# Expert matrices of pairs 4 to 11 loaded in one 4 MiB transfer each, with stored rows in natural order

### What is the reference?

```python
logits = (t @ w_r + b_r)
top_logit, top_e = lax.top_k(logits, 4)
gate = jax.nn.softmax(top_logit, axis=-1)
def expert_block(args):                      # for every expert e of 32
    xb, e = args
    gt = jnp.minimum(xb @ w_g[e] + b_g[e], 7.0)
    up = jnp.clip(xb @ w_u[e] + b_u[e], -7.0, 7.0)
    act = (up + 1.0) * (gt * jax.nn.sigmoid(1.702 * gt))
    return act @ w_d[e] + b_d[e]             # w_g, w_u, w_d: 1024 x 1024 each
out = jax.ops.segment_sum(ys * row_gate, row_tok, ...)
```

### Which lines change?

In loop bodies 2 to 5 (pairs 4 to 11) every expert matrix is one transfer over four slots, eight adjacent rows (32768 bytes) a partition. Each waits until the whole product that last used the slots is read, and a product waits for both its matrices at its first step. Row c of a chunk in these pairs is row 8k+c of the matrix; in the others it is still 512q+4k+r. The rows in `hn` are therefore stored in natural order, and the gather picks columns with a stride of eight or of four elements. The norm gain is also loaded in the new order, and VectorE's clamps write their results in the order of the pair. Slots are numbered so that a matrix begins at a multiple of four; the blocks of the first stage move by two slots. The first pair after the wide ones waits for whole products too.

```diff
+WIDE = range(2, LAST - 1)
+        g2_wide = expo2
         def slot_of(i, j):
             q = CPP * i + j
-            return (FRONT + q // 4 * 4 + q % 2 * 2 + q % 4 // 2) % RING
+            return (q // 4 * 4 + q % 2 * 2 + q % 4 // 2) % RING
+
+        def wide_slot(i, m, e):
+            return (CPP * i + 2 * QUARTERS * m + QUARTERS * e) % RING
+        def wide_rows(a):
+            return a.rearrange("p (k c) -> p c k", c=KC)
-            def fill_unit(p, i, j, src, blocked=False):
-                freed(p, j + 2, blocked)
+            def fill_unit(p, i, j, src, blocked=False, whole=False):
+                freed(p, j // (2 * QUARTERS) * 2 * QUARTERS + 2 * QUARTERS - 1 if whole and j < RING else j + 2, blocked)
+            def load_wide(n, i, pair):
+                for m, name in enumerate(("w_gate", "w_up", "w_down")):
+                    for e in range(2):
+                        slot = wide_slot(i, m, e)
+                        freed(n * 2 + i, 2 * QUARTERS * (m + 1) - 1, False)
+                        sp.dma_start(ring[:, slot:slot + QUARTERS].rearrange("p s r n -> p (s r n)"),
+                                     A[name][0, sp.snap(pair * 2 + e)].rearrange("(p r) n -> p (r n)", r=KC))\
+                          .then_inc(landed[slot // 2], 16)
-            with sp.Fori(1, LAST) as n:
+            with sp.Fori(1, WIDE[0]) as n:
                 for i in range(2):
                     load_pair(n, i, n * 2 + i)
+            with sp.Fori(WIDE[0], WIDE[-1] + 1) as n:
+                for i in range(2):
+                    load_wide(n, i, n * 2 + i)
+            with sp.Fori(WIDE[-1] + 1, LAST) as n:
+                for i in range(2):
+                    load_pair(n, i, n * 2 + i, i == 0)
-                    act.activation(hn[:, t, :].rearrange("p (q r k) -> p q r k", r=NEAR, k=P), in_rows(x[:, t, :]), ACT.Copy,
+                    act.activation(hn[:, t, :], x[:, t, :], ACT.Copy,
                                    scale=rstdb[:, t:t + 1]).then_inc(sem("rows_ready"), 1)
-            def gather():
+            def gather(wide=False):
                 for c in range(KC):
                     for t in range(T):
-                        ins = mm(bank[6 + c // 4][:, c % 4 * P:(c % 4 + 1) * P], hn[:, t, c * P:(c + 1) * P],
-                                 pick[:, t, :], t == 0, t == T - 1)
+                        cols = wide_rows(hn[:, t, :])[:, c, :] if wide else in_rows(hn[:, t, :])[:, c // NEAR, c % NEAR, :]
+                        ins = mm(bank[6 + c // 4][:, c % 4 * P:(c % 4 + 1) * P], cols, pick[:, t, :], t == 0, t == T - 1)
+            def wide_product(n, i, m, b0, lhs, operand, between={}):
+                for k in range(QUARTERS):
+                    if k in between:
+                        between[k]()
+                    if k == 0:
+                        for e in range(2):
+                            j = 2 * QUARTERS * m + QUARTERS * e
+                            pe.wait_ge(landed[wide_slot(i, m, e) // 2], landed_at(n, i, j))
+                    if k % 2 == 0:
+                        operand(k // 2)
+                    for nh in range(NH):
+                        for c in range(ROWS * k, ROWS * (k + 1)):
+                            part(i, m, k, b0, lhs, nh, c, [wide_slot(i, m, e) + k for e in range(2)])
+            def half_rows(a, b, h, wide):
+                if wide:
+                    return a.rearrange("p (c two k) -> p two c k", two=2, c=KC)[:, h], wide_rows(b)
+                return by_row(a, h), in_rows(b)
```

More of the change, by code:

```diff
@@ L189, in slot_of, with landed_at @@
             q = CPP * i + j
-            return (FRONT + q // 4 * 4 + q % 2 * 2 + q % 4 // 2) % RING
-        def landed_at(n, i, j):
+            return (q // 4 * 4 + q % 2 * 2 + q % 4 // 2) % RING
+        def wide_slot(i, m, e):
+            return (CPP * i + 2 * QUARTERS * m + QUARTERS * e) % RING
+        def landed_at(n, i, j, past_wide=False):
             unit = (CPP * i + j) // 4 * 2 + j % 2
-            return 16 * (unit // UNITS + 1) + n * (16 * CPP // UNITS)
+            count = 16 * (unit // UNITS + 1) + n * (16 * CPP // UNITS)
+            return count - len(WIDE) * (16 * CPP // UNITS) if past_wide and unit % 2 else count
         BACK = FRONT - RING + 1
@@ L254, in w_out_half @@
         def w_out_half(s):
-            return ring[:, 2 * s:2 * s + 2].rearrange("p s c n -> p (s c) n")
+            return ring[:, 2 * s + 2:2 * s + 4].rearrange("p s c n -> p (s c) n")
         def front_block(s):
-            return ring[:, 2 * s:2 * s + 2].rearrange("p s c n -> p (s c n)").rearrange("p (c n) -> p c n", c=KC)
+            return ring[:, 2 * s + 2:2 * s + 4].rearrange("p s c n -> p (s c n)").rearrange("p (c n) -> p c n", c=KC)
         def overflowed(eng):
@@ L322, in fill_unit, with load @@
                              src(j, NEAR).rearrange("p r n -> p (r n)")).then_inc(landed[slot // 2], 16)
-            def load(p, i, src, kept=(), by_half=(), blocked=False):
+            def load(p, i, src, kept=(), by_half=(), blocked=False, whole=False):
                 for g in range(0, CPP, 4):
@@ L334, in load @@
                         if len(halves) == 2:
-                            fill_unit(p, i, g + e, src, blocked)
+                            fill_unit(p, i, g + e, src, blocked, whole)
                         for j in halves[:len(halves) % 2]:
@@ L340, in _, with load_pair @@
                 load(i, i, lambda j, rows: chunk(i, j, rows), kept_aside, BY_HALF, i == 0)
-            def load_pair(n, i, pair):
+            def load_wide(n, i, pair):
[6 more added lines that the diff above has]
+                          .then_inc(landed[slot // 2], 16)
+            def load_pair(n, i, pair, whole=False):
                 def src(j, rows):
@@ L347, in src @@
                     return expert_rows(w[0, e], ROWS * (j % (2 * QUARTERS) // 2), rows)
-                load(n * 2 + i, i, src)
+                load(n * 2 + i, i, src, whole=whole)
             def fill_second(p, i, j, src):
@@ L479, in _ @@
             dma(rbias[:], A["router_b"].to_broadcast([P, E]), "rest_in")
+            act.wait_ge(sem("squared"), 1)
+            dma(g2_wide[:], A["norm2_g"][0].rearrange("(p r) -> p r", r=KC), "rest_in")
             for b in range(2):
@@ L516, in _ @@
                 act.activation(sigg[:, t, :], bank[t][:], ACT.Sigmoid).then_inc(sem("g_sig"), 1)
-            act.wait_ge(sem("rest_in"), 96)
+            act.wait_ge(sem("rest_in"), 112)
             for g in range(HEADS):
@@ L717, in _ @@
             tokens_first(4, "g_done", {(0, 1): 5, (0, 3): 6, (0, 5): 7, (0, 7): 8})
-            pe.wait_ge(sem("rest_in"), 96)
+            pe.wait_ge(sem("rest_in"), 112)
             pe.wait_ge(sem("consts_in"), 16)
@@ L798, in gather_tile @@
                 for c in chunks:
-                    ins = mm(bank[6 + c // 4][:, c % 4 * P:(c % 4 + 1) * P], hn[:, t, c * P:(c + 1) * P],
+                    ins = mm(bank[6 + c // 4][:, c % 4 * P:(c % 4 + 1) * P], in_rows(hn[:, t, :])[:, c // NEAR, c % NEAR, :],
                              pick[:, t, :], t == 0 and c % 4 == 0, t == T - 1 and c % 4 == 3)
@@ L879, in spread_gain, with product @@
                        True, True).then_inc(sem("normf_wide"), 1)
-            def product(n, i, m, b0, lhs, operand, between={}, late=False, last=False, steps=range(QUARTERS)):
+            def wide_product(n, i, m, b0, lhs, operand, between={}):
[11 more added lines that the diff above has]
+                            part(i, m, k, b0, lhs, nh, c, [wide_slot(i, m, e) + k for e in range(2)])
+            def product(n, i, m, b0, lhs, operand, between={}, late=False, last=False, steps=range(QUARTERS), past_wide=False):
                 for k in steps:
@@ L895, in product @@
                             continue
-                        pe.wait_ge(landed[slot_of(i, j + e) // 2], landed_at(n, i, j + e))
+                        pe.wait_ge(landed[slot_of(i, j + e) // 2], landed_at(n, i, j + e, past_wide))
                         if CPP * i + j + e in kept_aside:
@@ L911, in product, with part @@
                         part(i, m, k, b0, lhs, nh, c)
-            def part(i, m, k, b0, lhs, nh, c):
+            def part(i, m, k, b0, lhs, nh, c, slots=None):
                 j = 2 * QUARTERS * m + 2 * k
+                slots = slots or [slot_of(i, j + e) for e in range(2)]
                 for e in range(2):
@@ L918, in part @@
                     ins = mm(bank[b0 + nh][r, :], lhs[:, c, r],
-                             ring[:, slot_of(i, j + e), c % ROWS, nh * HALF:(nh + 1) * HALF],
+                             ring[:, slots[e], c % ROWS, nh * HALF:(nh + 1) * HALF],
                              m == 2 and c == 0, c == KC - 1)
@@ L935, in x_of @@
                     add_x(t, 1, True, False)
-                product(n, i, 2, 4, actT, operand, {1: lambda: x_of(0), 2: lambda: x_of(1)}, True, True, (0, 1, 2))
```

(83 more changed lines are left out.)

### Where does the old version spend its time?

The page is one execution under the profiler, slowest core; times in us unless marked ns, Lnnn a source line. Parts: engine busy times, 40 slices in busy tenths (PEclk is TensorE's granted clock), DMA queues, the critical chain, the costliest instruction groups (busy, mean ns, idle before and its releaser), DMA issues.

```text
span 1049.0 us, 12066 instructions
## 1 busy us (share of the span) xinstructions
PE 978.2 (93%) x4948; PEld 424.5 (40%) x4948; DVE 252.5 (24%) x495; ACT 105.3 (10%) x163; POOL 17.6 (2%) x26
## 2 busy tenths in 40 slices
PE   9999999999999898898989898997979898999987
PEld 8675534343434242434324242433324242434322
DVE  1564432212222122213112122212112122213111
ACT  2432210001000000001000000001000100001001
POOL 1000010100000000000000000000000000000001
PEclk9999999999999999999999999999999999999999
DMA  9972799999999999999999999999999999999995
GB/s 315 403 315 93 276 355 418 409 428 428 428 428 429 430 426 427 429 428 430 429 430 427 429 427 427 430 429 430 429 427 428 428 428 430 429 422 423 422 419 225
DMA packets 47085, 421.19 MB, mean 402 GB/s; under 512 B 7377, under 2 KB 10321, under 8 KB 19282
## 3 DMA queue, kind: packets, MB, share of 16 engines
q1 hardware_dynamic: 40816, 413.94, 94.2%
q10 hardware_dynamic: 6242, 6.85, 2.1%
HBM read 419.73 MB, written 1.05 MB: 401 GB/s over the span
## 4 chain that ended last, share of the span: by engine, by line
issue 81%; PE 18%; POOL 0%; DVE 0%; ACT 0%; POOLq 0%
PE bank L614 18%; POOL ring L247 0%; POOL work L450 0%; DVE work L1060 0%; PE bank L628 0%; POOL work L424 0%; PE bank L756 0%; ACT work L606 0%; DVE x L1192 0%; ACT work L575 0%; POOL rstdc L446 0%; POOLq L80 0%; PE bank L987 0%; PE bank L975 0%; DVE work L1228 0%
## 5 line engine op out<-in xcount | busy, mean ns | idle before, releaser
L614 PE MATMUL bank<-ring,work 128*64 128x512 f32 (+1 forms) x3202 | 748.3, 602 | 60.7 <-DMA ring<-in_w_up 41.7
L614 PEld LDWEIGHTS bank<-ring,work 128*64 128x64 f32 (+1 forms) x3202 | 257.1, 141 | 517.6 <-issue 517.2
L614 PE MATMUL bank<-work 128*32 128x32 f32 (+4 forms) x624 | 76.2, 301 | 2.1 <-POOL work L424 1.8
L1321 DVE TENSOR_SCALAR work<-bank 128x512 f32<-128x512 f32 x32 | 22.1, 692 | 210.3 <-PE bank L614 210.3
L1357 DVE COPY work<-bank 128x512 f32<-128x512 f32 x15 | 10.4, 692 | 237.6 <-PE bank L614 237.6
L614 PEld LDWEIGHTS bank<-work,hn 128*128 128x128 f32 x512 | 58.8, 192 | 12.8 <-issue 12.6
L614 PE MATMUL bank<-work,hn 128*128 128x128 f32 x512 | 62.6, 279 | 0.1
L614 PEld LDWEIGHTS bank<-work 128*32 128x32 f32 (+3 forms) x624 | 38.0, 141 | 43.4 <-issue 40.9
L1344 DVE TENSOR_SCALAR work<-bank 128x512 f32<-128x512 f32 x32 | 22.1, 692 | 94.6 <-PE bank L614 94.6
L1363 DVE TENSOR_TENSOR x<-bank,x 128x512 f32<-128x512 f32 x60 | 41.5, 692 | 11.1 <-PE bank L614 11.0
L614 PE MATMUL bank<-work,ring 128*128 128x256 f32 x192 | 42.2, 380 | 0.0
(11 more groups left out here) (140 smaller groups left out, 235.7 us busy)
## 6 DMA issues: line engine op xcount, KB each, us to landing
ring<-in_w_gate SPq DMA_DIRECT2D x56, 2048.0 KB, 26.9
ring<-in_w_up SPq DMA_DIRECT2D x52, 2048.0 KB, 26.4
ring<-in_w_down SPq DMA_DIRECT2D x50, 2048.0 KB, 26.9
ring<-in_w_down SPq DMA_DIRECT2D x22, 1024.0 KB, 10.3
ring<-in_w_up SPq DMA_DIRECT2D x22, 1024.0 KB, 27.0
ring<-in_w_gate SPq DMA_DIRECT2D x15, 1024.0 KB, 27.1
ring<-in_w_in SPq DMA_DIRECT2D x4, 2048.0 KB, 21.5
ring<-in_w_out SPq DMA_DIRECT2D x2, 2048.0 KB, 21.3
```

Of the source, the lines that this page charges most:

```text
L614: return pe.matmul(o, l, r, start=first, stop=last)
L1321: dve.tensor_scalar(by_row(gt, h), in_rows(bank[h][:]), LIMIT, None, ALU.min)\
```

### What were the times without the change?

| | value |
|---|---|
| median time | 1051.65 us |
| profiled execution: its own time / its span | 1050.95 us / 1049.0 us |
| TensorE busy | 978.2 us (93%) |
| VectorE, ScalarE, GpSimd busy | 252.5, 105.3, 17.6 us |
| main DMA queue | 40816 packets, 413.94 MB, 94.2% of 16 engines |
| HBM read over the span | 401 GB/s |
| median time from issue to landing, 2 MiB weight transfers | 26.4 to 26.9 us |

### What was expected?

The weight stream was taken to bound the kernel from about 200 us to the end. A gain of 4 us, less some 1 us for the coarse ring, gave 1048.5 us, 8 times in 10 between 1045.5 and 1054.5.

### Did it help?

Run time went up by 5.0%.

The changed kernel takes 1104.86 us (median of 4 runs, 1102.87 to 1108.15) against 1051.53 us before: the ratio is 1.0504, 95% interval 1.049 to 1.0518, 53 us slower. The profiled execution took 1105.99 us, its span is 1104.2 us.

The account below looks back on a forecast made before the run.

Parts of the forecast that it names:

- a faster stream: Pairs 4 to 11: 201 MB of weights at 433 GB/s take about 465 us instead of 469, a gain of 4 us.
- the coarse ring: Pairs 4 to 11: products wait for and free whole matrices, costing 0 to 0.3 us a pair, some 1 us in all.
- The rate of the packets: Weight stream: about 12 ns fixed a packet, so 1.210 us for a packet of 32 KiB, or 433 GB/s.
- the price of the strided gather: Gather's strided weight reads: 209 ns against 192, 0.5 us a pair, mostly hidden, and as much before pair 0.
- the margin of the coarse ring: Wide pairs: 17.8 of 19.4 us used, no bubble; 19.5 us with the lower clock, just at the edge.
- the end of the down product: Wide pairs: 14.5, 5.6 and 15.1 us from the up product's start; 15.9 us after the down weights landed.
- the restart of the stream: Weight queue in wide pairs: 1.9 us from issue to landing, taken from a small transfer.
- the lower clock: Up product after a gap of 4 to 5 us: loses 1.7 us, as 8.78 instead of 7.09 after 2.60 us idle.
- The side that the forecast named for a slower end: Low clock all up product or 3 us restart: holes of 1 us or more, 8 to 10 us, 1057 us; slower 0.20.

### Why was the prediction wrong?

**The forecast** was 1048.5 us, 4 us won by a faster stream and about 1 us lost to the coarse ring; measured were 1104.86 us against 1051.53.

**The rate of the packets held, the time that it was to win did not come.** From 8 KiB and 16 KiB packets the forecast estimated a fixed part of 12 ns a packet, 1.210 us for one of 32 KiB and 433 GB/s. In the trace of the changed kernel the median packet of 32 KiB takes 1.213 us, and a stretch of 14 us in which the stream never stops moves 433 GB/s. But the mean over all 6144 of these packets is 1.238 us, as much as two of 16 KiB took before (1.235 us), mostly because the first packets behind a hole take about 2.0 us. The 4 us of gain show in the total of no run.

**The step that failed first was the price of the strided gather:** "The strided weight reads of the gather (209 ns against 192) cost 0.5 us a pair". They cost 3.9 to 4.0 us. A weight load of the gather went from 192 to 332 ns, the gather of a pair from 3.84 to between 7.73 and 7.89 us. Nor were they "mostly hidden": the kernel was 14.5 us late by pair 3's gather, and in the wide pairs (4 to 11, with 4 MiB transfers) they lengthen the loop described below. The 209 ns were of a transposition that reads the token rows with a stride of four. It still takes 209 ns in the changed kernel, so it was no measure for a plain product's weight load. The trace doesn't tell which of that transposition's two operands was loaded as weights; I took it for the strided one. The Trainium skill, page SBUF — State Buffer, section Specifications (TRN2), says that memory lines have 16 bytes and that at least two reads must fall in one line for the full rate. A stride of four floats already breaks that, and the trace agrees: on average 329 ns a load with a stride of four and 334 ns with one of eight, against 192 ns packed.

**The second was the margin of the coarse ring:** "17.8 of 19.4 us, no bubble", the time from the landing of the down weights to the end of the down product, with the restart of the stream added, against the 19.4 us in which the stream still has the next gate weights to move. Three of its terms were too small. The end of the down product was put 35.2 us after the start of the up product; in a pair read from the trace it came after 40.4 us, when nearly all DMA engines had been out of packets for 2.3 us. Of the 5.2 us more, 3.5 are from the stretch with the gather and 1.7 from the lower clock. The restart of the stream was taken as 1.9 us, from a 64 KiB transfer; from issue to the start of the product that waits for two 4 MiB transfers it took 22.0 us, where 19.4 are pure stream, so 2.6 us. And the lower clock took 1.3 to 2.9 us from the up product, 18.0 us over the eight wide pairs, where the forecast had 1.7 us a pair. Even that 1.7 was one case of two: in the kernel before, after the same idle time of 2.6 us, the first half of the up product took 8.6 to 8.8 us in pairs 4, 7, 8 and 9, and 7.09 us in pairs 5, 6, 10 and 11. The forecast looked only at the end of the down product, too: with the packed gather the hole came after the up product, whose slower start let the gate transfers be issued only when most engines were running out of packets. The side that the forecast named for a slower end, a hole in each pair, is what happened; its size, 1 us or more a pair, was set without the gather.

**The main cause** is that these two meet. The natural row order doubled the gather, and the release by whole products put the gather into a closed loop: down product ends, transfers are issued, 22.0 us later the up product starts, then TensorE's work with the gather in it leads to the next end. A wide pair takes 62 to 65 us instead of 58.7. With only the gather's reads packed again (it then collects rows that are not the reference's, with the same sizes and waits) the changed kernel took 1066.3 us, 38.5 us less and 14.4 us above the kernel before. With only the strided gather, in the old ring, the kernel took 1064.7 us, 12.8 us above it, since the stream there never waits for the gather once the first four pairs are over. Together they cost 53 us, nearly twice the sum of 14.4 and 12.8. With the strided gather for the wide pairs alone the changed kernel took 1087.7 us: eight gathers, each 4 us longer, cost 21.4 us inside the loop, where the same pairs of the old ring had lost nothing.

**Where the 53 us lie,** in the profiled executions (55.2 us of span): 14.5 us up to pair 3's gather, all from the strided reads, as the strided gather in the old ring lost 14.6 us there. TensorE sets the pace in those pairs, its slots come free later, and the stream falls from 415 to 388 GB/s between 142 and 262 us (columns: window, its length, PE, PEld, DVE, ACT, POOL, granted clock, DMA share, GB/s; first the kernel before, then the changed one):

```profile
142.00:262.00 120.00, 119.34 (x578) 45.85 (x576) 29.77 (x57) 10.17 (x14) 8.09 (x8) 1.00 1.01 415
142.00:262.00 120.00, 119.34 (x542) 51.21 (x540) 27.14 (x50) 7.46 (x11) 8.09 (x8) 1.00 0.95 388
```

Another 40.1 us lie in pairs 4 to 11, where the whole-product ring costs 21.7 us with packed gathers and strided gathers cost nothing without that ring. The last 0.6 us lie behind; with packed gathers that part gave back 7.3 us. So not all of the 21.7 us is lost stream. In pair 4 with packed gathers TensorE waits 7.39 us for two whole gate matrices while the stream runs on at 428 GB/s, and the pair takes 66.6 us, not 58.1: TensorE falls behind the stream there, and catches up when the wide pairs are over (pair 12 takes 51.9 us).

**What remains of the ring without the strides** is the 14.4 us of the kernel with packed gathers. A part is the clock: after 5.5 us of idle time the up product runs at a granted clock of 0.50 (1.2 GHz) for its first microseconds. With extra products in that gap the median was 1058.4 us, 7.9 us less, and in its fastest run, 1051.8 us and so no slower than the kernel before, a steady pair took 58.3 us. For the 6.5 us between its median and the kernel before I have no run that tells the parts. Whatever else the change brought (the order of the rows in the clamps and the norm gain, the numbering of the slots) is part of the 14.4 us; it was not tried apart. With the whole-product release alone put into the kernel before, 2 MiB transfers and all, it took 1072.8 us, 20.8 us more, so the release by itself is enough for the holes.

### What carries over to other kernels?

A change of layout for the sake of a transfer moves the stride to some other reader; price that reader from a row of the same kind of instruction with the same access, or measure it by itself before anything else. When buffers are freed and waited for in larger pieces, write down the whole loop from release to issue to landing to release, with every engine's work in it: idle time that the finer ring hides becomes a part of the period. Check each release in the loop, not only the latest, and leave more than the restart of an empty stream as margin, counted from the last packet and not from the start of the product that waited for it.

### What did the runs show of the hardware?

- A weight load of 128x128 floats took 192 ns from adjacent columns, 329 ns from columns 16 bytes apart and 334 ns from columns 32 bytes apart. The gather took 7.73 us with the stride of four and 7.88 with that of eight: the first step off the packed order costs nearly everything, twice the stride only 0.15 us more.
- A queue that had run empty took 2.6 us beyond the 19.4 of the data for two 4 MiB transfers. Its first packets started 1.0 us behind the issue and took about 2.0 us each, where the later ones took 1.21 us. The Trainium skill, page DMA: Bandwidth & Descriptors, section Anatomy of one DMA — SWDGE (gpsimd) path, fits about 2.0 us of fixed time to one transfer that GpSimd issues. These were issued by the sync engine, and the trace shows 0.6 us more.
- Idle time gathered into one gap cost more than idle time in pieces. In the kernel before, with gaps of 2.6 us and less, the lower clock took 8.0 us over pairs 4 to 11, none in some pairs and 1.5 to 1.7 us in others. In the changed kernel, with one gap of 4.5 to 6.1 us a pair, it took 18.0 us, some in every pair. After a gap of 5.5 us half a product took 9.57 us instead of 7.09, at a granted clock of 0.50 for part of it.
- Packets of 32 KiB moved 433 GB/s in a stretch without a stop, against 429 with 16 KiB (median packets 1.213 and 0.612 to 0.613 us). With the same whole-product release, the kernel with 4 MiB transfers took 1066.3 us and the one with 2 MiB transfers 1072.8 us; the two also differ in the order of the rows and the numbering of the slots.
